# A two-layer trunk with experts: top-2 choice by counting, values first in layer 1's projection, per-head work shared out anew

### What does this kernel compute?

```python
def moe_swiglu(h, router, e_gate, e_up, e_down):
    logits = (h @ router).astype(jnp.float32)
    top_vals, top_idx = lax.top_k(logits, TOP_K)
    gates = jax.nn.softmax(top_vals, axis=-1)
    combine = jnp.sum(jax.nn.one_hot(top_idx, N_EXPERTS, dtype=jnp.float32) * gates[..., None], axis=-2)
    ...

def odd_mixer(h, w_in, b_i, b_f, conv_w, conv_b, wq_head, wk_head, hnorm_g, w_out):
    proj = h @ w_in
    u, v, o, i_pre, f_pre = jnp.split(...)
    u = jax.nn.silu(causal_depthwise_conv(u, conv_w, conv_b))
    q, k = per-head products of u
    h_tilde = mlstm_chunkwise(q, k, vh, log_i, log_f)   # num / max(|nq|, exp(-m))
    hc = jax.nn.sigmoid(o) * h_tilde
    hc = rms_norm(hc, hnorm_g)                          # per head
    return hc @ w_out
```

### Which lines change?

- Attention of layer 0: `keep_busy` of 3 and 9 becomes 1 and 3.
- Down projection of layer 0: the last two steps are taken together, bank by bank.
- Layer 1's norm and projection: a token tile at a time; the values' columns come before u's (their weights are loaded first); the fillers around it are renumbered.
- mLSTM heads: |nq| and its maximum in two VectorE steps instead of three; the per-head variance on GpSimd; the scaling by it on ScalarE, three heads behind.
- Routing: an expert's rank is the number of larger logits (and equal earlier ones), from a table `earlier` that replaces `pick_order`.
- Zeroing of the expert slots waits for both scaled token tiles.
- Final norm: token tile 1 is multiplied by the gain ahead of its power -1/2, and the last scaling is shared by VectorE and ScalarE.

```diff
@@ ring of weight tiles
+    front.insert(len(front) - 6, front.pop(len(front) - 4))
@@ gpsimd: constants
-            pool.iota(pick_order[:, :, :], pattern=[[0, TT], [-1, NE]], base=NE, channel_multiplier=0,
-                      allow_small_or_imprecise_dtypes=True).then_inc(pool_chain, 1)
...
+            pool.memset(earlier[:, :, :], 1.0).then_inc(pool_chain, 1)
+            pool.wait_ge(pool_chain, 16)
+            pool.affine_select(out=earlier[:, :, :], in_=earlier[:, :, :], compare_op=ALU.is_ge, fill=0.0, base=-1,
+                               pattern=[[1, NE], [-1, NE]], channel_multiplier=0).then_inc(pool_chain, 1)
...
             zeros = hT[:, 0:4, :].rearrange("p a b -> p (a b)")
+            pool.wait_ge(xn_ready, 2 * 3)
             pool.memset(zeros, 0.0).then_inc(zeros_ready, 1)
...
             for h in range(H):
+                pool.wait_ge(hsq_ready, TT * h + TT)
+                pool.tensor_scalar(S3(32)[:, :, h], S3(31)[:, :, h], 1.0 / P, EPS, ALU.mult, ALU.add).then_inc(hvar_ready, 1)
                 pool.wait_ge(hvar_ready, h + 1)
                 pool.tensor_tensor(S3(33)[:, :, h], S3(32)[:, :, h], minus_half[:, 0:TT], ALU.pow).then_inc(hrstd_ready, 1)
@@ scalar
             norm_squares(2)
-            norm_hi(2)
+            for t in range(TT):
+                for k in range(KD):
+                    if k % 4 == 0:
+                        act.wait_ge(xT_ready, 4 * 2 + 2 * t + k // 4 + 1)
+                    act.activation(n_hi[2][:, k, t * P:(t + 1) * P], turned_tile(t, k), ACT.Copy,
+                                   scale=prm[:, G_NORM[2] + k:G_NORM[2] + k + 1]).then_inc(nhi_ready, 1)
...
-                if n == 8:
+                if n == 10:
                     for c in range(KD):
                         act.wait_ge(conv1_tap, (TAPS1 - 1) * KD + c + 1)
                         act.activation(uT[:, c, :], uT[:, c, :], ACT.Silu,
...
-            for h in range(H + 2):
+            for h in range(H + 3):
...
-                if h >= 2:
+                if h >= 3:
+                    act.wait_ge(hrstd_ready, h - 2)
+                    for t in range(TT):
+                        v = hc[:, t, (h - 3) * P:(h - 2) * P]
+                        act.activation(v, v, ACT.Copy, scale=S3(33)[:, t, h - 3:h - 2]).then_inc(hn_ready, 1)
+                if 2 <= h < H + 2:
                     for t in range(TT):
...
             norm_squares(4)
+            act.wait_ge(moe_done, 5)
+            act.wait_ge(rstd_ready, TT * 4 + 2)
+            act.activation(xn[:, 1, 512:1024], xg_last[:, 512:1024], ACT.Copy, scale=ss[:, 2, 1:2]).then_inc(sq_done, 1)
@@ vector
             norm_rows(2, 1)
-            norm_lo(2)
+            for t in range(TT):
+                for k in range(KD):
+                    if k % 4 == 0:
+                        dve.wait_ge(nhi_ready, KD * (2 + t) + k + 4)
+                    cols = slice(t * P, (t + 1) * P)
+                    dve.scalar_tensor_tensor(out=n_lo[:, k, cols], in0=turned_tile(t, k), scalar=prm[:, G_NORM[2] + k:G_NORM[2] + k + 1],
+                                             in1=n_hi[2][:, k, cols].bitcast(F32), op0=ALU.mult, op1=ALU.subtract).then_inc(nlo_ready, 1)
...
-                    link(dve.tensor_copy(S3(22)[:, :, h], nq))
-                    link(dve.scalar_tensor_tensor(out=S3(23)[:, :, h], in0=S3(22)[:, :, h], scalar=-1.0, in1=S3(22)[:, :, h],
+                    link(dve.scalar_tensor_tensor(out=S3(23)[:, :, h], in0=nq, scalar=-1.0, in1=S3(21)[:, :, h],
                                                   op0=ALU.mult, op1=ALU.max))
-                    link(dve.tensor_tensor(S3(24)[:, :, h], S3(23)[:, :, h], S3(21)[:, :, h], ALU.max))
+                    link(dve.tensor_tensor(S3(24)[:, :, h], nq, S3(23)[:, :, h], ALU.max))
...
-                if 2 <= i < H + 2:
-                    h = i - 2
-                    dve.wait_ge(hsq_ready, TT * h + TT)
-                    dve.tensor_scalar(S3(32)[:, :, h], S3(31)[:, :, h], 1.0 / P, EPS, ALU.mult, ALU.add).then_inc(hvar_ready, 1)
-                if i >= 3:
-                    h = i - 3
-                    dve.wait_ge(hrstd_ready, h + 1)
-                    for t in range(TT):
-                        v = hc[:, t, h * P:(h + 1) * P]
-                        dve.tensor_scalar(v, v, S3(33)[:, t, h:h + 1], None, ALU.mult).then_inc(hn_ready, 1)
...
-            first_max(L, p1, oh1, ss[:, 5, :])
-            link(dve.scalar_tensor_tensor(out=S(l2), in0=S(oh1), scalar=NEG, in1=S(L), op0=ALU.mult, op1=ALU.add))
-            first_max(l2, p2, oh2, ss[:, 6, :])
-            dve.tensor_tensor(S(8), S(oh1), S(oh2), ALU.add).then_inc(mask_ready, 1)
+            link(dve.tensor_tensor(diffs, S3(L).unsqueeze(2).broadcast_to(order4), S3(L).unsqueeze(3).broadcast_to(order4), ALU.subtract))
+            for t in range(TT):
+                link(dve.scalar_tensor_tensor(out=ahead[:, t, :, :], in0=diffs[:, t, :, :], scalar=0.0, in1=earlier[:, :, :],
+                                              op0=ALU.is_equal, op1=ALU.mult))
+            link(dve.scalar_tensor_tensor(out=ahead, in0=diffs, scalar=0.0, in1=ahead, op0=ALU.is_gt, op1=ALU.add))
+            link(dve.tensor_reduce(S(p1).rearrange("p (t e) -> p t e", t=TT), ahead, AX_X, ALU.add))
+            dve.tensor_scalar(S(8), S(p1), 2.0, None, ALU.is_lt).then_inc(mask_ready, 1)
+            dve.tensor_scalar(S(oh2), S(p1), 1.0, None, ALU.is_equal).then_inc(dve_chain, 1)
+            dve.tensor_scalar(S(oh1), S(p1), 0.0, None, ALU.is_equal).then_inc(dve_chain, 1)
...
+            link(dve.tensor_reduce(ss[:, 5, :], S3(L), AX_X, ALU.max))
+            link(dve.tensor_tensor(S(l2), S(L), S(oh2), ALU.mult))
+            link(dve.tensor_reduce(ss[:, 6, :], S3(l2), AX_X, ALU.add))
...
-            norm_scale(4)
+            norm_var(4, 0)
+            dve.wait_ge(moe_done, 4)
+            dve.tensor_tensor(xg_last, xres[:, 1, :], gfin[:, :], ALU.mult).then_inc(moe_done, 1)
+            norm_var(4, 1)
...
+            dve.tensor_scalar(xn[:, 1, 0:512], xg_last[:, 0:512], ss[:, 2, 1:2], None, ALU.mult).then_inc(fin_ready, 1)
@@ tensor
                 if 1 <= i < 7:
-                    keep_busy(3 if i < 4 else 9, 3)
+                    keep_busy(1 if i < 4 else 3, 3)
...
+            for n in range(N_DOWN, N_IN1 - 2):
+                pe.wait_ge(hidlo_ready, n - N_DOWN + 1)
+                pe.wait_ge(llo_ready, n + 1)
                 for m in (0, 2, 1, 3):
...
+            pe.wait_ge(hidlo_ready, N_IN1 - N_DOWN)
+            pe.wait_ge(llo_ready, N_IN1 - 1)
+            for m in (0, 2, 1, 3):
+                first, last = down_part(N_IN1 - 2, m)
+                if m == 0:
+                    first.then_inc(lsplit_used, 1)
+                    pe.wait_ge(llo_ready, N_IN1)
+                first, last = down_part(N_IN1 - 1, m)
+                if m == 3:
+                    first.then_inc(lsplit_used, 1)
+                last.then_inc(proj_ready, 1)
+
+            def turn_tile(t):
+
+                pe.wait_ge(xn_ready, 2 * 2 + t + 1)
+                for k in range(KD):
+                    last = pe.transpose(turned_tile(t, k), xn[:, t, k * P:(k + 1) * P], ident[:, :])
+                    if k % 4 == 3:
+                        last.then_inc(xT_ready, 1)
+
+            def values_part(t, h):
+
+                n = N_IN1 + h
+                w = [l_w[:, n % SPLITS, part, :].rearrange("p (k n) -> p k n", k=KD // 2) for part in range(2)]
+                if t == 0:
+                    pe.wait_ge(llo_ready, n + 1)
+                for kk in range(KD // 2):
+                    k = h * (KD // 2) + kk
+                    pe.wait_ge(nlo_ready, KD * (2 + t) + k + 1)
+                    first, last = three(ps[1 + t][:, :], ([v[:, k, t * P:(t + 1) * P] for v in (n_hi[2], n_lo)],
+                                                          [v[:, kk, :] for v in w]), k == 0, k == KD - 1)
+                    if kk == 0 and t == h:
+                        first.then_inc(lsplit_used, 1)
+                if h:
+                    last.then_inc(v1_ready, 1)
+
+            pe.wait_ge(res_added, 5)
+            keep_busy(14, 0)
+            turn_tile(0)
+            keep_busy(6, 0)
+            values_part(0, 0)
+            turn_tile(1)
+            values_part(0, 1)
+            values_part(1, 0)
+            values_part(1, 1)
             for c in range(KD // 2):
-                half_feature(N_IN1 + c, ps[1 + c], 2, c == 0).then_inc(u1_ready, 1)
+                half_feature(N_IN1 + 2 + c, ps[3 + c], 2).then_inc(u1_ready, 1)
```

More of the change, by code:

```diff
@@ L95, in bass_hybrid_trunk @@
     T_U = T_DOWN + DOWNS
-    T_V1, T_O1, T_QK1, T_OUT1 = T_U + 2, T_U + 4, T_U + 6, T_U + 7
+    T_QK1, T_OUT1 = T_U + 6, T_U + 7
     FRONT = T_OUT1 + 2
@@ L162, in bass_hybrid_trunk @@
         slot_no = sb("slot_no", [P, CAP])
-        pick_order = sb("pick_order", [P, TT, NE])
         row_base = sb("row_base", [P, TT, NE])
+        earlier = sb("earlier", [P, NE, NE])
```

(99 more changed lines are left out.)

### What did one profiled run look like?

How to read it: one execution, slowest core, us unless ns; L and a number is a source line. 1 busy time by engine, 2 the same in 40 slices (tenths; PEclk the granted TensorE clock), 3 DMA queues, 4 the chain that set the end, 5 groups by cost and what they waited for, 6 DMA issues and landing times.

```text
span 1453.5 us, 18001 instructions
## 1 busy us (share of the span) xinstructions
PE 1420.7 (98%) x7384; PEld 1203.4 (83%) x7384; DVE 1143.2 (79%) x955; ACT 938.9 (65%) x840; POOL 71.2 (5%) x96
## 2 busy tenths in 40 slices
PE   7999999999999999999999999999999999999997
PEld 6977999988887788888888888888888888888885
DVE  5895555544756888888898898888888889888996
ACT  4434444334554677877777777787787777777774
POOL 6000000003001100000000000000000000001300
PEclk9999999999999999999999999999999999999999
DMA  8621555458633899999999999999999999999990
GB/s 275 220 64 59 163 185 174 176 180 314 239 136 124 315 412 402 381 405 376 368 387 379 376 377 383 386 362 394 375 375 398 375 382 367 384 387 363 410 349 31
DMA packets 156770, 443.54 MB, mean 305 GB/s; under 512 B 7840, under 2 KB 44920, under 8 KB 156680
## 3 DMA queue, kind: packets, MB, share of 16 engines
q1 hardware_dynamic: 152040, 425.47, 77.5%
q0 software_dynamic: 4496, 16.32, 2.9%
q10 hardware_dynamic: 144, 0.52, 0.1%
HBM read 427.02 MB, written 15.27 MB: 304 GB/s over the span
## 4 chain that ended last, share of the span: by engine, by line
PE 94%; DVE 3%; ACT 1%; issue 1%; DMA 1%; SPq 0%; POOL 0%; POOLq 0%; DVEq 0%; ACTq 0%
PE bank L1937 21%; PE bank L1917 14%; PE bank L1920 14%; PE bank L1913 14%; PE bank L1584 8%; PE bank L1586 8%; PE bank L1585 8%; PE bank L1949 2%; PE bank L1513 1%; PE bank L1695 1%; PE bank L1666 1%; DMA ring<-in_l_w_in_dram 1%; DVE l_w L1063 0%; PE bank L1881 0%; ACT l_w L771 0%
## 5 line engine op out<-in xcount | busy, mean ns | idle before, releaser
L1370 DVE TENSOR_TENSOR w_lo<-ring,w_hi 128x2048 fp32r<-128x2048 f32 x336 | 767.7, 2290 | 105.8 <-ACT w_hi L945 58.0
L945 ACT ACTIVATE w_hi<-ring 128x2048 fp32r<-128x2048 f32 x336 | 634.7, 1914 | 80.2 <-PE bank L1937 41.3
L1913 PE MATMUL bank<-w_hi,x_hi 128*128 128x512 f32 x896 | 244.6, 395 | 0.0
L1917 PE MATMUL bank<-w_hi,x_lo 128*128 128x512 f32 x896 | 240.1, 390 | 0.4 <-DVE x_lo L1428 0.4
L1920 PE MATMUL bank<-w_lo,x_hi 128*128 128x512 f32 x896 | 239.7, 389 | 0.0
L1063 DVE TENSOR_TENSOR l_w<-ring,l_w 128x2048 fp32r<-128x2048 f32 x62 | 142.2, 2294 | 115.3 <-ACT l_w L771 115.1
L1917 PEld LDWEIGHTS bank<-w_hi,x_lo 128*128 128x128 f32 x896 | 168.1, 188 | 36.7 <-DVE x_lo L1428 0.9
L1920 PEld LDWEIGHTS bank<-w_lo,x_hi 128*128 128x128 f32 x896 | 168.2, 188 | 35.3
L1913 PEld LDWEIGHTS bank<-w_hi,x_hi 128*128 128x128 f32 x896 | 164.5, 188 | 31.3
L771 ACT ACTIVATE l_w<-ring 128x2048 fp32r<-128x2048 f32 x62 | 118.5, 1913 | 68.0 <-PE bank L1584 54.7
L1584 PE MATMUL bank<-n_hi,l_w 128*128 128x256 f32 x544 | 152.7, 281 | 2.3 <-DVE n_lo L1055 1.1
(11 more groups left out here) (310 smaller groups left out, 1325.7 us busy)
## 6 DMA issues: line engine op xcount, KB each, us to landing
ring<-in_l_e_gate_dram SPq DMA_DIRECT2D x56, 2048.0 KB, 10.4
ring<-in_l_e_up_dram SPq DMA_DIRECT2D x56, 2048.0 KB, 10.5
ring<-in_l_e_down_dram SPq DMA_DIRECT2D x56, 2048.0 KB, 11.2
ring<-in_l_w_in_dram SPq DMA_DIRECT2D x12, 1024.0 KB, 8.1
ring<-in_l_w_gate_dram SPq DMA_DIRECT2D x11, 1024.0 KB, 5.3
ring<-in_l_w_up_dram SPq DMA_DIRECT2D x11, 1024.0 KB, 7.8
ring<-in_l_w_in_dram SPq DMA_DIRECT2D x5, 2048.0 KB, 9.1
ring<-in_l_w_down_dram SPq DMA_DIRECT2D x5, 2048.0 KB, 8.0
```

Source lines behind the costliest of these rows:

```text
L945: act.activation(split_view(w_hi, u), unit_view(s, u), ACT.Copy).then_inc(hi_ready, 1)
L1370: dve.tensor_tensor(split_view(w_lo, u), unit_view(s, u), split_view(w_hi, u).bitcast(F32), ALU.subtract).then_inc(lo_ready, 1)
L1913: pe.matmul(o, x_hi[:, k, :], w[0][:, kk, :], start=(k == 0), stop=False)
L1917: pe.matmul(o, x_lo[:, k, :], w[0][:, kk, :], start=False, stop=False)
```

### How fast was the old version?

| | us |
|---|---|
| median of 3 runs | 1453.27 (1453.11 to 1454.23) |
| the profiled execution | 1455.25 |
| its span | 1453.5 |
| TensorE (PE) busy | 1420.7 (98%) |
| VectorE (DVE) busy | 1143.2 (79%) |
| ScalarE (ACT) busy | 938.9 (65%) |
| GpSimd (POOL) busy | 71.2 (5%) |
| mean granted TensorE clock | 0.996 |
| layer 0's attention with the convolution | about 80 to 124 |
| start of layer 1's input projection | 347.5 |
| heads of the mLSTM | about 427 to 446 |
| first expert's full stream | from about 490 |
| last expert product | 1441.7 |

### What happened to the run time?

New time over old: 1.0048, so close to no change.

| | before | changed |
|---|---|---|
| median, us | 1453.59 | 1460.35 |
| lowest and highest of 5 runs, us | 1453.11 to 1454.67 | 1458.27 to 1463.67 |
| the profiled execution, us | 1455.25 | 1458.27 |
| its span, us | 1453.5 | 1456.5 |

The ratio is 1.0048, with a 95% interval of 1.0037 to 1.0059: slower by half a per cent, about 6.8 us. The range of the prediction ended at 1457.0.

The account below looks back on a forecast made before the run. TensorE was taken to bound almost every stage (1420.7 of 1453.5 us). Terms: attention -2.6, layer 1's start +2.2, heads +0.5, routing -0.6, final norm -0.5, sum -1.0, so 1452.3 us, range 1448.5 to 1457.0.

Parts of the forecast that it names:

- Start of layer 1, +2.2 us net.: Layer 1's start: residual sums about 4.1 us later, some 3 us won back, about 1 us of transposes added; net +2.2 us.
- some 3: Layer 1's start: first product needs only one token tile, so some 3 of 8.7 us after the last down product go.
- the rest of the projection was taken to be unchanged: Layer 1's projection after its first product: no term in the sum except about 1 us for the second tile's transposes.
- The attention wins 2.6 us.: Attention's last heads, layer 0: with three fillers instead of nine, VectorE's 2.66 us idle before the last scores goes; -2.6 us.
- the way to the other side: TensorE idle before layer 1 and per attention head lowers its clock, ScalarE waits on GpSimd; about 1457.5 us; slower 0.24.
- The heads lose 0.5 us.: mLSTM heads: VectorE loses work, but GpSimd also makes the variance and ScalarE waits for it between two heads; +0.5 us.
- Routing wins 0.6 us.: Routing: twelve small steps become six longer, about 1.45 us; TensorE's ten fillers last till 480.67, so only 0.6 us won.
- The final norm wins 0.5 us.: End of the last normalisation: its 1.29 us product is shared, winning about 0.5 us.

### Why was the prediction wrong?

The main cause of the slowdown is layer 1's front part, by two waits of TensorE: one for a column of cumulated gates that VectorE makes, one for the residual sums ahead of the layer. From the last down product to the first per-head product it took 80.59 us before, 80.38 us with that part of the change taken back, and 87.07 to 87.75 us in the three kernels profiled that have that part unaltered. With that part of the change taken back the kernel took 1454.01 us, a ratio to before of 0.9997 (0.9988 to 1.0007); with that part alone, on the kernel before, 1461.13 us, a ratio of 1.0051 (1.0034 to 1.0068); the whole change has 1.0048 (1.0037 to 1.0059).

The first of the waits is for the column. With the values' products first, those of u come later, and the 32 taps (multiply-add steps) of its convolution begin on VectorE at 391.2 us instead of 378.0. They stand in VectorE's program, between the low parts of the weights, ahead of the two small steps that make the column. TensorE reached the column's transposes at 406.9 us and stood idle 2.95 us; behind that the clock fell to 0.50 in this execution and took another 1.56 us (the last weight tile of the projection: 12.98 us, 11.42 before). The fall came in one of four profiled executions that had this wait; the wait came in all four. With the transposes put one half tile later in TensorE's program, and nothing else changed, the kernel took 1457.49 us, 1.0021 (1.0011 to 1.0031) instead of 1.0048. The sum of the wait and of the clock behind it in one trace is 4.5 us; 0.27% is 3.9 us.

The second is the start of layer 1. The last two down steps, taken bank by bank, release their shared split buffer at the end, so ScalarE's and VectorE's splits of a weight tile slide in between the last down product and the residual sums. With the steps in order as well, the time was 1453.18 us, 1.0000 (0.9990 to 1.0009), and the way from the last down product to the first one of layer 1 was 6.55 us instead of 11.29. Alone, that edit gave 1458.42 us, 1.0042 (1.0027 to 1.0057), which leaves the size of its own share loose: its one profiled execution was the fastest of five, 4.5 us below their median, with a front part of 81.45 us, and what the slower four spent their time on is not shown. On top of the later transposes the same edit took 0.21% off, from 1.0021 to 1.0000; the two together are well measured.

Point by point, against what was forecast (1452.3 us, between 1448.5 and 1457.0):

- *"Start of layer 1, +2.2 us net."* The mechanism was right and so was the shift of the sums: they moved by 4.08 us against the last down product (from 0.63 us ahead to 3.45 behind), forecast as 4.1. The first product came 2.39 us later by that measure, forecast as 1.1 (4.1 less some 3; with the 1 us of transposes that makes 2.1, not 2.2). The "some 3" us that the token-tile order was to win measured 2.35: with the down steps in order the way to the first product was 6.55 us, against 8.90 before. The rest is the clock, at least in part: it was 0.50 in part of the fillers, 28 records took 4.97 us where they took 3.29 at full clock, and they ended 0.8 us after the scaled tile was there. The second tile's transposes took 1.03 us in the stream, as forecast, but the way from the first product to the column was only 0.52 us longer.
- *The step that failed outright: the rest of the projection was taken to be unchanged.* The sum had only the start of the layer and the transposes for layer 1, and no term for VectorE's order of work behind the move of u. It measured 2.95 us of idle time and up to 1.56 us of low clock. Everything it needed was in the trace before: the taps in VectorE's timeline (four groups, 2.2 and 3 times 3.25 us, between splits of 2.29 us), a wait for the column that was already 0.25 us, so no slack at all, and a diff that starts the taps two loop steps later, behind u.
- *"The attention wins 2.6 us."* This term was mis-sized, and partly from the start: the 2.66 us of idle time were read from an execution whose clock had fallen at 81 us, at the head of the stage. In two other kernels with the nine fillers and a clock of 1.00 throughout, VectorE's idle time there was 1.15 us, and the subtraction behind the heads began at 115.70 and 115.80 us instead of 117.21. With few fillers the idle time was 0.48 us at the least, so some 0.7 us was to be won. On the other side TensorE, with fewer fillers, fell to the low clock in all five profiled executions that had them. In two the fall was over by 111.4 us, ahead of the last scores, and the subtraction began at 114.99 and 115.58 us; in three it lay between 108.7 and 119 us, and the subtraction began at 117.23, 117.85 and 118.40 us. Putting the fillers back into the changed kernel gave 1461.23 us, 1.0053 (1.0036 to 1.0070), no different from the changed kernel. The forecast named the clock, with the 4 us of idle time ahead of layer 1 (3.79 measured), only as the way to the other side and left it out of the sum.
- *"The heads lose 0.5 us."* They and the output projection behind them won 0.44 us. ScalarE does wait for GpSimd's power (0.49 us at one head). But TensorE waits 1.2 us for the last scaled heads, now ScalarE's, where it waited 2.4 us, in two waits, for VectorE's before; the forecast had put nothing down for that wait.
- *"Routing wins 0.6 us."* It won 0.78 us: six steps in 1.66 us instead of twelve in 2.46.
- *"The final norm wins 0.5 us."* It lost 0.3 us: 11.82 us from the last products to the end instead of 11.51. The step that was forecast did come: the second half of the output was sent off 7.92 us after the start of the last products instead of 8.49, 0.57 us sooner. But from there to the end 3.92 us passed instead of 3.05. The product of token tile 1 (1.23 us) now stands on VectorE ahead of token tile 0's scaling, and GpSimd's first power took 1.56 us instead of 0.58 (below), so the first half was sent off later, 7.45 us after the start of the last products instead of 6.48. Both halves now leave within 0.47 us, where the first used to leave 2.01 us ahead; that this makes the second one slower was not tested.

What the run that ends on 1.0000 also tells: with both waits away layer 1's front part is 2.26 us shorter than before (78.33 against 80.59), in line with norm and product a token tile at a time. That no net gain is left in its median is not settled by the runs; the low clock in the attention and the 0.3 us at the end of the kernel are the candidates that the traces show.

### What carries over to other kernels?

When a diff reorders the products of a stage that keeps TensorE busy without a break, follow each consumer engine's whole program, not only the products: work that hangs on the moved result slides down in that engine's queue and pushes what stands behind it, and a hand-over without slack (0.25 us of wait here) becomes a wait of 2.95 us. When steps are interleaved to finish one result early, look for a shared buffer whose release moves to the end, and for what stands in program order between that release and the result. Filler products that look like dead time went with a clock of 1.00 over the attention's last heads (98 to 124 us) in all three traces that had nine of them a head, and with a fall there in all five that had three; read the stage's granted clock before they are counted as a gain. Here the total time shows neither a gain nor a loss from them.

### What did the runs show of the hardware?

A GpSimd and a VectorE instruction that run side by side can lengthen one another. In the final norm GpSimd's power -1/2 of 128x1 values took 0.58 us before the change; in the changed kernel a VectorE product of two SBUF tensors (128x1024, 1.23 us) runs beside it, and the chain of waits has it at 1.56 us:

```profile
1449.11 1.23 DVE L1533 TENSOR_TENSOR ye<-xres,gfin 128x1024 f32<-128x1024 f32 x1
1449.23 2.09 POOL L675 TENSOR_TENSOR ss<-ss,minus_half 128x1 f32<-128x1 f32 x2 [79.97 <-DVE ss L1065]
```

GpSimd's two powers (x2 in that row) took 2.08 to 2.09 us together in the six kernels with this order of work; in the kernel with layer 1's part alone, which has the old end, they took 0.58 and 0.54, as before the change. ScalarE's sum of squares runs beside the power in both orders, so it is not the cause. The Trainium skill ("SBUF — State Buffer", section "SBUF: two separate sides") says that VectorE, with two SBUF inputs, and a GpSimd instruction that reads SBUF share a port pair that one holds for its whole instruction while the other is blocked. The trace agrees, as GpSimd's first power ends about 0.45 us after VectorE's product, at 1450.8 us. The times of short GpSimd instructions are rough in the profile, but VectorE's rows show the same: its scaling, which needs the power, began at 1450.82 us, after 0.37 us of idle time. The other direction shows too, here with a VectorE scaling of one SBUF tensor: the scaling of token tile 1 took 1.41 us before, while GpSimd filled a tile with zeros, and 0.76 us in the changed kernel, where the zeroing waits for it; 0.75 us was also the time of token tile 0 before the change, with no zeroing beside it.

An idle stretch of one length was followed by the low clock in one execution and not in another. In the attention 0.90 us of TensorE's idle time, at about 103 us, stood right ahead of a fall in the changed kernel and in the one with the down steps in order; in the kernel without layer 1's part and in the one with both edits the same stretch was there and the clock stayed at 1.00 until 111 us, behind a stretch of 2.20 us. The same 2.95 to 2.97 us of idle time at the column was followed by a fall in one execution and by none in three. No run shows what decides it.
